# Gated units made by VectorE from PSUM between convolution taps, and TensorE's order moved up

## The chip, the cores and the metric

The kernel runs on one core of a Trainium2 chip. The time is the device time of one execution in microseconds; the core's engines are TensorE (PE), VectorE (DVE), ScalarE (ACT), GpSimd (POOL) and SyncE (SP), which issues most DMAs.

## What is computed

One decoder block on 512 tokens and 16 learned meta tokens, 1024 channels, all in float32. The part that the change touches:

```python
hn = rmsnorm(h, norm1_g[i]); proj = hn @ w_in[i]
q, k, v, og, dlow, glu, gates = jnp.split(proj, IN_OFFSETS, axis=-1)
log_a = log_sigmoid(dlow @ w_decay_up[i] + b_decay[i]) / GLA_TAU
o = gla_chunked(q, k, v, log_a)            # gated linear attention, 4 heads
...
u_val, u_gate = jnp.split(glu, 2, axis=-1)
u = u_val * jax.nn.sigmoid(u_gate)         # the gated unit
u = causal depthwise convolution of u, 31 taps, + conv_b[i]
u = jax.nn.silu(layernorm(u, conv_ln_g[i], conv_ln_b[i]))
branch_b = u @ w_pw2[i]
h = h + (g_a * branch_a + g_b * branch_b) @ w_out[i]
y = hier_moe(rmsnorm(h, norm2_g[i]), ...)  # 64 experts, 2 per token
```

## The kernel before

Activations lie transposed, channels on the 128 partitions, in eight blocks of 128 channels. The five engines run programs written out by hand; semaphores alone order them. All weights pass through SBUF in chunks that SP loads.

**Projections in pairs.** TensorE makes 528 columns of a projection (512 tokens and 16 meta tokens) in two PSUM banks of 264, a pair. There are four pairs of banks; pair `u` may be written when pair `u - 4` has been taken (`next_pair`). The order is value and gate of the gated unit for blocks 0 to 7, the low-rank decay product (line 591), key head 0, the four decay products (line 600), key heads 1 to 3. ScalarE takes each pair: it copies the value to `glu_t`, and makes tanh of half the gate (lines 976, 979). POOL makes the unit from both (lines 1181 to 1183: a product, then two sums into `U`) and counts `u_ready`. For each head ScalarE makes relu, abs, exp and ln of the decay, and POOL adds two of these (line 1187, `decay_taken`); ScalarE's head `h` waits for the sum of head `h - 2`, because it reuses its buffers.

**The convolution.** VectorE runs it over `U`, two channel blocks at a time: one `tensor_scalar` for each block (line 1387), then 60 taps (line 1384), each reading `U` and `cv` from SBUF. POOL sums the finished blocks (line 1194). Behind the taps VectorE makes the cumulative sums of the decay (line 1395), subtracts the channel mean that TensorE spreads (line 1400), and, when the variance is known, scales (line 1415) and applies the gated activation with ScalarE.

**Single banks.** Queries, values and gates go into four single banks (`next_single`, lines 620 and 637; the values' chunk `j`, token block `i`). The mean of the conv norm is a matmul of TensorE (line 644) after token block 1 of the second values chunk, its variance (line 653) after that chunk, its spread over the partitions (line 725) before gates projection 2.

**Attention in slots.** 24 gates projections follow, one to a slot; behind each TensorE carries out the slot's list of attention tasks: `lv` (a level of scores in a block of 128 tokens, from an operand that VectorE, ScalarE and POOL make in turn, `e_mul`), `diag`, `kd`, `o` (the output), `S` (the state), `ss` (row sums of squares), `bc` (their spread). Tasks begin in slot 3, two to a slot up to slot 12, then the rest spread evenly. On POOL each slot's tasks stand in the same order, so the power of `ss` (line 1172) and the square of the output at `o` (line 1230) stand ahead of the products of a later `lv` (lines 1219, 1220).

**The experts.** 192 weights of 2 MB stream through ten slots; the first six loads are issued ahead of or during the output projection, loads 6 to 8 when its last chunk has been used, the later ones as slots come free:

```python
used(sp, len(chunks) - 1)
expert_load(6)
...
for m in range(NSLOTS, 3 * NE):
    sp.wait_ge(sem("weights_used"), m - NSLOTS + 1)
    expert_load(m)
```

## Time and profile before

| | us |
|---|---|
| median of 3 runs | 1635.76 |
| lowest, highest | 1635.27, 1637.58 |
| profiled execution | 1636.13 |
| its span | 1634.4 |
| TensorE busy | 1426.1 |
| VectorE, ScalarE, POOL busy | 510.5, 178.5, 310.8 |

The time of an execution is a little more than the span from its first to its last instruction. Busy times are sums over the whole span; what limits a stage has to be read from that stage. The granted clock is TensorE's, as a mean of a stretch (1.00 is 2.4 GHz; the lower level is 1.2 GHz).

### The profile page before, as it was taken

What the parts mean: (1) busy time and instruction counts of PE and PEld (TensorE: products, weight loads), DVE (VectorE), ACT (ScalarE), POOL (GpSimd) and SP (SyncE); (2) the same over time, 40 slices, a digit from 0 to 9 for tenths busy, and PEclk for the clock granted to TensorE, in tenths of its full rate; (3) what the DMA queues carried; (4) which work ended last, traced back from release to release, by engine and by line L of the source; (5) the groups of instructions that cost most, each with busy time, mean ns of one, the idle gap of its engine ahead of it and who ended that gap; (6) DMA issues with size and microseconds to landing.
All of it is one profiled execution on the core that took longest, in us unless ns stands there. A gap on an engine that the chain in (4) does not pass through costs nothing.

```text
span 1634.4 us, 18487 instructions
## 1 busy us (share of the span) xinstructions
PE 1426.1 (87%) x7942; PEld 825.7 (51%) x7942; DVE 510.5 (31%) x906; ACT 178.5 (11%) x328; POOL 310.8 (19%) x260
## 2 busy tenths in 40 slices
PE   8999999999989999999987887887787787787786
PEld 7887544455555446655444444444444444444442
DVE  2789993545543215511111111111111111111114
ACT  3003212211110002000000000000000000000001
POOL 2587203433430000111110010010010010001000
PEclk9999999899999999999999999999999999999999
DMA  6214121111112644999999999999999999999974
GB/s 216 86 70 155 58 97 52 52 52 53 52 52 65 252 167 178 383 419 425 424 424 425 424 424 425 425 425 425 424 426 424 426 424 425 426 425 425 424 317 182
DMA packets 72449, 467.97 MB, mean 286 GB/s; under 512 B 15004, under 2 KB 23512, under 8 KB 48303
## 3 DMA queue, kind: packets, MB, share of 16 engines
q1 hardware_dynamic: 62351, 456.38, 68.0%
q0 software_dynamic: 10000, 10.40, 1.8%
q8 instruction: 63, 1.03, 0.3%
q14 instruction: 19, 0.16, 0.0%
q10 hardware_dynamic: 16, 0.00, 0.0%
HBM read 466.33 MB, written 24.64 MB: 300 GB/s over the span
## 4 chain that ended last, share of the span: by engine, by line
PE 46%; DMA 46%; POOL 3%; DVE 3%; issue 1%; ACT 0%; POOLq 0%; DVEq 0%; ACTq 0%
DMA arena<-w_ed 20%; PE PS L620 15%; DMA arena<-w_eg 15%; DMA arena<-w_eu 12%; PE PS L842 7%; PE PS L554 6%; PE PS L749 3%; PE PS L637 3%; PE PS L857 3%; POOL arena L1181 2%; PE PS L680 2%; PE PS L530 1%; PE PS L713 1%; PE PS L707 0%; PE PS L938 0%
## 5 line engine op out<-in xcount | busy, mean ns | idle before, releaser
L842 PE MATMUL PS<-arena 128*64 128x256 f32 x4096 | 499.6, 395 | 100.7 <-DMA arena<-w_eg 79.9
L842 PEld LDWEIGHTS PS<-arena 128*64 128x64 f32 x4096 | 305.2, 136 | 296.5 <-issue 133.5
L857 PE MATMUL PS<-arena 128*64 128x512 f32 x1024 | 233.2, 596 | 62.6 <-DMA arena<-w_ed 62.6
L620 PE MATMUL PS<-arena 128*128 128x512 f32 x576 | 256.4, 602 | 0.7 <-ACT arena L985 0.7
L1772 DVE COPY arena<-PS 128x256 f32<-128x256 f32 x64 | 27.1, 424 | 536.7 <-PE PS L851 536.5
L1258 POOL DMA_INDIRECT y_rows<-arena,to_rows x62 | 61.9, 999 | 679.1 <-ACT arena L1112 670.4
L620 PEld LDWEIGHTS PS<-arena 128*128 128x128 f32 x576 | 109.7, 193 | 133.3 <-issue 131.3
L857 PEld LDWEIGHTS PS<-arena 128*64 128x64 f32 x1024 | 79.3, 136 | 188.2 <-issue 185.1
L1384 DVE SCALAR_TENSOR_TENSOR arena<-arena 128x512 f32<-128x512 f32 x240 | 169.0, 779 | 0.0
L554 PE MATMUL PS<-arena 128*128 128x264 f32 x608 | 136.0, 386 | 1.2 <-ACTq L1001 1.2
L554 PEld LDWEIGHTS PS<-arena 128*128 128x128 f32 x608 | 115.3, 190 | 21.6 <-ACTq L1001 1.7
L1709 DVE SCALAR_TENSOR_TENSOR arena<-arena,PS 128x256 f32<-128x256 f32 x64 | 26.9, 421 | 242.5 <-ACT arena L1119 242.5
L1119 ACT ACTIVATE arena<-PS 128x256 f32<-128x256 f32 x64 | 24.5, 383 | 622.9 <-PE PS L842 622.9
L1181 POOL TENSOR_TENSOR arena<-arena 128x528 f32<-128x528 f32 x8 | 75.0, 9376 | 49.2 <-ACT arena L979 49.2
L1112 ACT ACTIVATE arena<-PS 128x512 f32<-128x512 f32 x64 | 38.2, 597 | 272.0 <-PE PS L857 265.7
L1250 POOL DMA_INDIRECT arena<-hn_rows,idx_pair x31 | 32.6, 1050 | 159.0 <-PE PS L833 135.2
L749 PE MATMUL PS<-arena 128*128 128x512 f32 x128 | 56.2, 594 | 1.7 <-DVEq L1524 1.7
L637 PE MATMUL PS<-arena 128*128 128x512 f32 x128 | 55.8, 594 | 0.0
L1172 POOL TENSOR_TENSOR arena<-arena 128x1 f32<-128x1 f32 (+2 forms) x18 | 12.3, 682 | 177.8 <-DVE arena L1530 135.4
L1776 DVE TENSOR_TENSOR arena<-PS,arena 128x1024 f32<-128x1024 f32 x31 | 38.0, 1224 | 14.3 <-PE PS L833 14.1
L637 PEld LDWEIGHTS PS<-arena 128*128 128x128 f32 x128 | 24.2, 190 | 31.3 <-issue 30.5
L1459 DVE COPY_PREDICATED arena<-masks,PS 128x512 f32<-128x512 uint8 x32 | 23.5, 733 | 50.8 <-PE PS L680 44.3
(231 smaller groups left out, 918.3 us busy)
## 6 DMA issues: line engine op xcount, KB each, us to landing
arena<-w_eg SPq DMA_DIRECT2D x64, 2048.0 KB, 47.5
arena<-w_eu SPq DMA_DIRECT2D x64, 2048.0 KB, 46.8
arena<-w_ed SPq DMA_DIRECT2D x64, 2048.0 KB, 47.0
arena<-w_in SPq DMA_DIRECT2D x10, 2048.0 KB, 7.8
arena<-w_in SPq DMA_DIRECT2D x8, 1024.0 KB, 9.4
y_rows<-arena SPq DMA_DIRECT2D x8, 512.0 KB, 11.8
arena<-w_pw SPq DMA_DIRECT2D x2, 2048.0 KB, 8.3
arena<-w_out SPq DMA_DIRECT2D x2, 2048.0 KB, 17.2
```

Of the source, the lines that this page charges most:

```text
L554: t = pe.matmul(PS[0:rows, b + hf, 0:HALF], w[:, k, cols], hnT[:, k, HALF * hf:HALF * hf + HALF], start=(k == 0), stop=(k == KT - 1))
L620: t = pe.matmul(PS[:, b, :], w[:, k, P * c:P * c + P], moving[:, k, 0:T], start=(k == 0), stop=(k == KT - 1))
L637: t = pe.matmul(PS[:, b, :], hnT[:, k, P * i:P * i + P], w[:, k, :], start=(k == 0), stop=(k == KT - 1))
L680: m = pe.matmul(PS[:, bank, P * h:P * h + P], ev[:, h, :], ev[:, h, :], start=True, stop=True)
L749: t = pe.matmul(PS[:, b, :], GT[:, k, P * i:P * i + P], w[:, k, :], start=(k == 0), stop=(k == KT - 1))
L842: t = pe.matmul(PS[CAP * g:CAP * g + CAP, bank, 256 * a:256 * a + 256], xv[:, k, col0:col0 + CAP], w[:, k, g], start=(k == 0), stop=(k == ...
L857: t = pe.matmul(PS[CAP * g:CAP * g + CAP, 6 + e, :], hT[e][:, j % 2, j // 2, :], w[:, j, 512 * g:512 * g + 512], start=(j == 0), stop=(j = ...
L1112: act.activation(ysb[e], PS[:, 6 + e, :], ACT.Copy).then_inc(sem(f"y_taken{e}"), 1)
L1181: link(pool.tensor_tensor(g, g, v, ALU.mult))
L1258: pool.indirect_dma_start(y_d, bass.IndirectOffsetOnAxis(ap=to_rows[:, n:n + 1], axis=0), ysb[e], None, bounds_check=4 * T - 1, oob_is_err ...
L1384: m = dve.scalar_tensor_tensor(out=cv[:, d, :], in0=U[:, d, t:t + T], scalar=cw(t, d), in1=cv[:, d, :], op0=ALU.mult, op1=ALU.add)
L1776: dve.tensor_tensor(xT[i % 2], PS[:, 0:2, :].rearrange("p a (k t) -> p (a k) t", k=4), norm2_pk.rearrange("p (k o) -> p k o", o=1).to_broa ...
```

## The change

- **Gated units.** ScalarE no longer copies values; it makes the tanh of the gate alone, in four buffers. POOL's lines 1181 to 1183 are gone. VectorE makes (tanh + 1) * value in three instructions for a block, with the value read from PSUM (`glu`): blocks 0 and 1 before the taps, 2 to 7 between taps at the places of `glu_at`. A value's pair of banks is freed by `u_ready`, all others by `pair_free` (`pair_taken`).
- **Decay.** TensorE makes the low-rank product before value and gate of block 7, and the four decay products in turn with the key projections; ScalarE takes them in that order.
- **Conv norm.** The mean matmul comes one token block of the values earlier, the variance after token block 2, the spread before the first gates projection.
- **Attention.** Tasks begin in slot 2.

```diff
--- before
+++ after
@@ -313,7 +313,7 @@
-        chunk_end = [("pair_done", 4 * n + 4) for n in range(4)] + [("pair_done", 16 + 4 + 5)] + [("single_done", n) for n in (4, 9, 14)]
+        chunk_end = [("pair_done", 4 * n + 4 + n // 3) for n in range(4)] + [("pair_done", 16 + 4 + 5)] + [("single_done", n) for n in (4, 9, 14)]
         chunk_end += [("single_done", 14 + 4 * n + 4) for n in range(10)]
         def conv_done(c):
...
@@ -361,10 +361,10 @@
         s_tasks = [t for t in tasks if t[0] in ("kdm", "lv", "diag", "kd", "ss", "bc")]
         a_tasks = [t for t in tasks if t[0] in ("Sm", "o", "S")]
-        NSLOT = 24
+        NSLOT, FIRST_SLOT = 24, 2
         slots = [[] for _ in range(NSLOT)]
         left = list(tasks)
-        for b in range(3, NSLOT):
+        for b in range(FIRST_SLOT, NSLOT):
             n = 2 if b < 13 else -(-len(left) // (NSLOT - b))
             for _ in range(min(n, len(left))):
                 slots[b].append(left.pop(0))
...
@@ -386,6 +386,16 @@
             use("sgl_act")
         for _ in range(8 + 8):
             use("sgl_dve")
+
+        PAIRS = ["value", "gate"] * 7 + ["low", "value", "gate", "key", "decay", "decay", "key", "decay", "key", "decay", "key"]
+        pair_taken = []
+        for n, kind in enumerate(PAIRS):
+            values = PAIRS[:n + 1].count("value")
+            pair_taken.append(("u_ready", values) if kind == "value" else ("pair_free", n + 1 - values))
+
+        def pair_no(kind, n):
+
+            return [u for u, k in enumerate(PAIRS) if k == kind][n]
         def linker(eng, name):
...
@@ -543,7 +553,8 @@
                 u = pair[0]
                 pair[0] += 1
                 if u >= 4:
-                    pe.wait_ge(sem("pair_free"), u - 3)
+                    s, n = pair_taken[u - 4]
+                    pe.wait_ge(sem(s), n)
                 return 2 * (u % 4)
             def proj528(w, cols, rows=P):
...
@@ -574,35 +585,45 @@
             for a, (r0, n) in enumerate(((0, P), (P, 120), (PB, R_END))):
                 t = pe.transpose(PS[:, 7, r0:r0 + n], prow[0:n, a, :], ident[0:n, 0:n])
             t.then_inc(sem("prm_turned"), 1)
+            def decay_low():
+
+                pe.wait_ge(sem("decay_w_loaded"), 80)
+                b = next_pair()
+                for k in range(KT):
+                    g = 32 * (k % 4)
+                    for hf in range(2):
+                        t = pe.matmul(PS[g:g + 32, b + hf, 0:HALF], wdl[:, k, :], hnT[:, k, HALF * hf:HALF * hf + HALF],
+                                      start=(k < 4), stop=(k >= 4))
+                t.then_inc(sem("pair_done"), 1)
+
+            def decay_up(h):
+                b = next_pair()
+                for hf in range(2):
+                    t = pe.matmul(PS[:, b + hf, 0:HALF], wup[:, P * h:P * h + P], dlow[:, HALF * hf:HALF * hf + HALF],
+                                  start=True, stop=True)
+                t.then_inc(sem("pair_done"), 1)
             for n in range(4):
                 w = chunk_ready(n)
                 for c in range(2):
+                    if n == 3 and c:
+                        decay_low()
                     if n or c:
                         proj528(w, slice(P * c, P * c + P))
                     if c:
                         pe.wait_ge(sem("prm_ready"), 2)
                     proj528(w, slice(256 + P * c, 256 + P * c + P))
-            pe.wait_ge(sem("decay_w_loaded"), 80)
-            b = next_pair()
-            for k in range(KT):
-                g = 32 * (k % 4)
-                for hf in range(2):
-                    t = pe.matmul(PS[g:g + 32, b + hf, 0:HALF], wdl[:, k, :], hnT[:, k, HALF * hf:HALF * hf + HALF],
-                                  start=(k < 4), stop=(k >= 4))
-            t.then_inc(sem("pair_done"), 1)
             w = chunk_ready(C_K)
             proj528(w, slice(0, P))
             pe.wait_ge(sem("dlow_ready"), 1)
-            for h in range(H):
-                b = next_pair()
-                for hf in range(2):
-                    t = pe.matmul(PS[:, b + hf, 0:HALF], wup[:, P * h:P * h + P], dlow[:, HALF * hf:HALF * hf + HALF],
-                                  start=True, stop=True)
-                t.then_inc(sem("pair_done"), 1)
-            for h in range(1, H):
-                proj528(w, slice(P * h, P * h + P))
-            pe.wait_ge(sem("pair_free"), pair[0])
+            decay_up(0)
+            decay_up(1)
+            proj528(w, slice(P, 2 * P))
+            decay_up(2)
+            proj528(w, slice(2 * P, 3 * P))
+            decay_up(3)
+            proj528(w, slice(3 * P, 4 * P))
+            pe.wait_ge(sem(pair_taken[-1][0]), pair_taken[-1][1])
             single = [0]
...
@@ -638,21 +659,19 @@
                     t.then_inc(sem("single_done"), 1)
                     if j and i == 0:
                         meta_values(0)
-                    if j and i == 1:
                         pe.wait_ge(sem("conv_summed"), 8)
                         pe.matmul(PS[:, 6, :], mean_w, conv_sum, start=True, stop=True).then_inc(sem("ln_mean"), 1)
+                    if j and i == 2:
+                        pe.wait_ge(sem("ln_sq_used"), 8)
+                        for a in range(NT):
+                            t = pe.matmul(PS[:, 7, a:a + 1], sq_sum[:, P * a:P * a + P], mean_w[:, 0:1], start=True, stop=True)
+                        t.then_inc(sem("ln_var"), 1)
                 b = next_single()
                 for k in range(KT):
                     g = 32 * (k % 4)
                     t = pe.matmul(PS[g:g + 32, b, :], hnT[:, k, T - 16:T + META], w[:, k, :], start=(k < 4), stop=(k >= 4))
                 t.then_inc(sem("single_done"), 1)
-
-            pe.wait_ge(sem("ln_sq_used"), 8)
-            for i in range(NT):
-                t = pe.matmul(PS[:, 7, i:i + 1], sq_sum[:, P * i:P * i + P], mean_w[:, 0:1], start=True, stop=True)
-            t.then_inc(sem("ln_var"), 1)
-
             n_e, n_s, n_a = [0], [0], [0]
...
@@ -719,14 +738,14 @@
                 n = C_GATES + b // 4
                 if b % 4 == 0:
                     w = chunk_ready(n)
-                if b == 2:
+                if b == 0:
                     pe.wait_ge(sem("ln_diag"), 1)
                     pe.matmul(PS[:, 7, :], ones, view(RST, 512), start=True, stop=True).then_inc(sem("ln_spread"), 1)
                 proj512(w, b % 4, hnT)
                 if b == 0:
                     meta_values(1)
-                if b == 3:
+                if b == FIRST_SLOT:
                     pe.wait_ge(sem("vm_taken"), 2)
                     pe.wait_ge(sem("ln_scaled"), 8)
...
@@ -969,41 +987,45 @@
             def split(t):
                 return t.rearrange("p (a t) -> p a t", a=2)
+            def take_low():
+                u = pair_no("low", 0)
+                act.wait_ge(sem("pair_done"), u + 1)
+                link(act.activation(split(dlow), pair_view(u), ACT.Copy))
+                act.nop().then_inc(sem("dlow_ready"), 1)
+                act.nop().then_inc(sem("pair_free"), 1)
             for c in range(8):
-                if c >= 2:
-                    act.wait_ge(sem("u_ready"), c - 1)
+                if c == 7:
+                    take_low()
+                u = pair_no("gate", c)
+                if c >= 4:
+                    act.wait_ge(sem("u_ready"), c - 3)
                 act.wait_ge(sem("pair_done"), u + 1)
-                act.activation(split(glu_t[c % 2]), pair_view(u), ACT.Copy).then_inc(sem("pair_free"), 1)
-                u += 1
-                act.wait_ge(sem("pair_done"), u + 1)
-                act.activation(split(glu_t[2 + c % 2]), pair_view(u), ACT.Tanh, scale=0.5).then_inc(sem("pair_free"), 1)
-                u += 1
+                act.activation(split(glu_t[c % 4]), pair_view(u), ACT.Tanh, scale=0.5).then_inc(sem("pair_free"), 1)
             def keys(h):
-                nonlocal u
+                u = pair_no("key", h)
                 act.wait_ge(sem("pair_done"), u + 1)
                 act.activation(split(Kf[:, h, :]), pair_view(u), ACT.Copy).then_inc(sem("pair_free"), 1)
-                u += 1
-            act.wait_ge(sem("pair_done"), u + 1)
-            link(act.activation(split(dlow), pair_view(u), ACT.Copy))
-            act.nop().then_inc(sem("dlow_ready"), 1)
-            act.nop().then_inc(sem("pair_free"), 1)
-            u += 1
-            keys(0)
-            act.wait_ge(sem("u_ready"), 8)
-
-            for h in range(H):
+
+            def decay(h):
+                u = pair_no("decay", h)
                 act.wait_ge(sem("pair_done"), u + 1)
                 if h >= 2:
                     act.wait_ge(sem("decay_taken"), h - 1)
                 act.activation(split(glu_t[h % 2]), pair_view(u), ACT.Relu, scale=-1.0, bias=par(R_BD, h))
                 link(act.activation(split(glu_t[2 + h % 2]), pair_view(u), ACT.Abs, scale=-1.0, bias=par(R_BD, h)))
                 act.nop().then_inc(sem("pair_free"), 1)
-                u += 1
                 link(act.activation(glu_t[2 + h % 2], glu_t[2 + h % 2], ACT.Exp, scale=-1.0))
                 act.activation(glu_t[2 + h % 2], glu_t[2 + h % 2], ACT.Ln, bias=1.0).then_inc(sem("decay_logs"), 1)
-            for h in range(1, H):
-                keys(h)
+            keys(0)
+            act.wait_ge(sem("u_ready"), 8)
+            decay(0)
+            decay(1)
+            keys(1)
+            decay(2)
+            keys(2)
+            decay(3)
+            keys(3)
             s = 0
             for h in range(H):
...
@@ -1174,13 +1195,6 @@
             for pos, i in enumerate(ORDER1):
                 n = P if i < NT else META
                 rsqrt(rs[0:n, i:i + 1], "ms_ready", pos + 1, "rs_ready", n)
-
-            for c in range(8):
-                v, g = glu_t[c % 2], glu_t[2 + c % 2]
-                pool.wait_ge(sem("pair_free"), 2 * c + 2)
-                link(pool.tensor_tensor(g, g, v, ALU.mult))
-                pool.tensor_tensor(U[:, c, 30:542], g[:, 0:T], v[:, 0:T], ALU.add)
-                pool.tensor_tensor(U[:, c, 14:30], g[:, T:L], v[:, T:L], ALU.add).then_inc(sem("u_ready"), 1)
             for h in range(H):
                 pool.wait_ge(sem("decay_logs"), h + 1)
...
@@ -1374,10 +1388,24 @@
                 link(dve.tensor_scalar(masks[:, n, :], xf, float(2 * w), None, ALU.is_lt))
+            def glu(c):
+
+                u = pair_no("gate", c)
+                dve.wait_ge(sem(pair_taken[u][0]), pair_taken[u][1])
+                g, b = glu_t[c % 4], 2 * (pair_no("value", c) % 4)
+                for at, a0, n, bank, from_ in ((30, 0, HALF, b, 0), (30 + HALF, HALF, T - HALF, b + 1, 0), (14, T, META, b + 1, T - HALF)):
+                    m = dve.scalar_tensor_tensor(out=U[:, c, at:at + n], in0=g[:, a0:a0 + n], scalar=1.0,
+                                                 in1=PS[:, bank, from_:from_ + n], op0=ALU.add, op1=ALU.mult)
+                m.then_inc(sem("u_ready"), 1)
+            glu_at = {(0, 11): 2, (0, 21): 3, (2, 1): 4, (2, 10): 5, (2, 20): 6, (4, 0): 7}
+            glu(0)
+            glu(1)
             n = 0
             for c in range(0, 8, 2):
                 dve.wait_ge(sem("u_ready"), c + 2)
                 for t in range(TAPS):
+                    if (c, t) in glu_at:
+                        glu(glu_at[c, t])
                     for d in (c, c + 1):
                         if t:
                             dve.wait_ge(sem("conv_taps"), n - 1)
```

VectorE, from the first instruction of the convolution on. Before:

```order
L1387 TENSOR_SCALAR arena<-arena 128x512 x2
L1384 SCALAR_TENSOR_TENSOR arena<-arena 128x512 x60
L1387 TENSOR_SCALAR arena<-arena 128x512 x2
L1384 SCALAR_TENSOR_TENSOR arena<-arena 128x512 x60
L1387 TENSOR_SCALAR arena<-arena 128x512 x2
```

And after, from the unit of block 1 on (line 1397 is the gated unit, 1415 and 1412 are the lines 1387 and 1384 of before):

```order
L1397 SCALAR_TENSOR_TENSOR arena<-arena,PS 128x264
L1397 SCALAR_TENSOR_TENSOR arena<-arena,PS 128x248
L1397 SCALAR_TENSOR_TENSOR arena<-arena,PS 128x16
L1415 TENSOR_SCALAR arena<-arena 128x512 x2
L1412 SCALAR_TENSOR_TENSOR arena<-arena 128x512 x20
L1397 SCALAR_TENSOR_TENSOR arena<-arena,PS 128x264
L1397 SCALAR_TENSOR_TENSOR arena<-arena,PS 128x248
L1397 SCALAR_TENSOR_TENSOR arena<-arena,PS 128x16
L1412 SCALAR_TENSOR_TENSOR arena<-arena 128x512 x20
```

Sixty taps that ran in one row are now split by three instructions for each unit, in the first two channel pairs.

TensorE, from the second values chunk to the first attention task. Before, from token block 1 on (637 values, 644 mean, 648 meta rows, 653 variance, 620 gates; 725, the spread, comes after two gates projections):

```order
L637 MATMUL PS<-arena 128x512 [waits sgl_act]
L637 MATMUL PS<-arena 128x512 x7
L644 MATMUL PS<-arena 128x512 [waits conv_summed]
L637 MATMUL PS<-arena 128x512 [waits sgl_act]
L637 MATMUL PS<-arena 128x512 x7
L637 MATMUL PS<-arena 128x512 [waits sgl_act]
L637 MATMUL PS<-arena 128x512 x7
L648 MATMUL PS<-arena 32x512 [waits sgl_act]
L648 MATMUL PS<-arena 32x512 x7
L653 MATMUL PS<-arena 128x1 [waits ln_sq_used]
L653 MATMUL PS<-arena 128x1 x3
L620 MATMUL PS<-arena 128x512 [waits sgl_act,chunk_loaded2]
```

And after (658 values, 664 mean, 668 variance, 673 meta rows, 744 spread, 641 gates, 652 the meta values' product, 693 the first task):

```order
L664 MATMUL PS<-arena 128x512 [waits conv_summed]
L658 MATMUL PS<-arena 128x512 [waits sgl_act]
L658 MATMUL PS<-arena 128x512 x7
L658 MATMUL PS<-arena 128x512 [waits sgl_act]
L658 MATMUL PS<-arena 128x512 x7
L668 MATMUL PS<-arena 128x1 [waits ln_sq_used]
L668 MATMUL PS<-arena 128x1 x3
L658 MATMUL PS<-arena 128x512 [waits sgl_act]
L658 MATMUL PS<-arena 128x512 x7
L673 MATMUL PS<-arena 32x512 [waits sgl_act]
L673 MATMUL PS<-arena 32x512 x7
L744 MATMUL PS<-arena 128x512 [waits ln_diag,chunk_loaded2]
```

The mean stands ahead of token block 1, the variance ahead of token block 3, and the spread ahead of all gates projections.

TensorE, slot 15 of attention. Before, from behind the slot's projection to the next one (620 gates, 680 `lv`, 689 `ss`):

```order
L680 MATMUL PS<-arena 128x128 [waits e_mul,score_taken]
L680 MATMUL PS<-arena 128x128 x3
L680 MATMUL PS<-arena 128x128 [waits e_mul,score_taken]
L680 MATMUL PS<-arena 128x128 x3
L689 MATMUL PS<-arena 128x1 [waits o_sq,score_taken]
L689 MATMUL PS<-arena 128x1 x7
L620 MATMUL PS<-arena 128x512 [waits sgl_dve,chunk_loaded0]
L620 MATMUL PS<-arena 128x512 x7
```

And after (641 gates, 699 `lv`, 708 `ss`), from the same gates projection on:

```order
L641 MATMUL PS<-arena 128x512 [waits sgl_dve]
L641 MATMUL PS<-arena 128x512 x7
L708 MATMUL PS<-arena 128x1 [waits o_sq,score_taken]
L708 MATMUL PS<-arena 128x1 x7
L699 MATMUL PS<-arena 128x128 [waits e_mul,score_taken]
L699 MATMUL PS<-arena 128x128 x3
L699 MATMUL PS<-arena 128x128 [waits e_mul,score_taken]
L699 MATMUL PS<-arena 128x128 x3
```

The sums of squares of block 1 stood last in their slot, with a projection behind them; they now stand first, with two `lv` tasks behind them.

## Rows read from the trace of the kernel before

**Rows 1.** The chain that ended last, in order of time: start us, us, what.

```profile
105.78 36.09 POOL arena L1181
...
786.36 39.09 DMA arena<-w_ed
```

**Rows 2.** VectorE's timeline, 20 to 300 us: start us, us, engine, line, operation.

```profile
51.76 1.00 DVE L1387 TENSOR_SCALAR arena<-arena 128x512 f32<-128x512 f32 x2 [19.32 <-POOL arena L1183]
52.68 39.84 DVE L1384 SCALAR_TENSOR_TENSOR arena<-arena 128x512 f32<-128x512 f32 x60
...
100.87 39.83 DVE L1384 SCALAR_TENSOR_TENSOR arena<-arena 128x512 f32<-128x512 f32 x60
...
146.26 49.48 DVE L1384 SCALAR_TENSOR_TENSOR arena<-arena 128x512 f32<-128x512 f32 x60
...
238.23 7.61 DVE L1395 TENSOR_TENSOR_SCAN arena<-arena 128x128 f32<-128x128 f32 x20
...
247.33 4.87 DVE L1400 TENSOR_TENSOR arena<-arena,PS 128x512 f32<-128x512 f32 x8 [1.49 <-PE PS L644]
...
279.69 4.87 DVE L1415 TENSOR_TENSOR arena<-arena,PS 128x512 f32<-128x512 f32 x8 [13.87 <-PE PS L725]
```

**Rows 3.** POOL's timeline, 20 to 300 us, the same columns.

```profile
63.06 30.62 POOL L1181 TENSOR_TENSOR arena<-arena 128x528 f32<-128x528 f32 x1 [11.41 <-ACT arena L979]
...
146.38 1.78 POOL L1181 TENSOR_TENSOR arena<-arena 128x528 f32<-128x528 f32 x1
...
154.58 1.61 POOL L1187 TENSOR_TENSOR arena<-arena 128x528 f32<-128x528 f32 x1 [4.12 <-ACT arena L1004]
...
195.16 3.12 POOL L1194 TENSOR_TENSOR arena<-arena 128x512 f32<-128x512 f32 x2 [17.19 <-DVE arena L1384]
...
237.73 3.39 POOL L1194 TENSOR_TENSOR arena<-arena 128x512 f32<-128x512 f32 x2 [39.45 <-DVE arena L1384]
...
249.50 9.73 POOL L1200 TENSOR_TENSOR arena<-arena 128x512 f32<-128x512 f32 x7
```

**Rows 4.** TensorE's timeline, 140 to 300 us.

```profile
145.13 5.51 PE L600 MATMUL PS<-arena 128*128 128x264 f32 x16 [2.32 <-ACTq L989]
...
151.89 21.63 PE L554 MATMUL PS<-arena 128*128 128x264 f32 x96 [1.24 <-ACTq L1001]
...
174.21 27.73 PE L620 MATMUL PS<-arena 128*128 128x512 f32 x64 [0.70 <-ACT arena L985]
...
238.26 1.03 PE L631 MATMUL PS<-arena 128*16 128x512 f32 x2
...
295.50 0.96 PE L674 MATMUL PS<-arena 128*16 128x128 f32 x4 [2.12 <-POOL arena L1211]
```

**Rows 5.** Busy time by stretch; the last three are clock, DMA share, GB/s.

```profile
280.00:300.00 20.00, 17.11 (x43) 8.21 (x42) 16.79 (x30) 9.48 (x15) 7.59 (x8) 0.89 0.28 98
300.00:320.00 20.00, 20.00 (x61) 10.22 (x60) 7.35 (x11) 2.54 (x5) 5.76 (x8) 0.85 0.02 8
460.00:480.00 20.00, 16.74 (x75) 11.77 (x74) 6.88 (x14) 3.45 (x6) 8.78 (x11) 0.91 0.29 106
```

**Rows 6.** ScalarE's timeline, 20 to 200 us.

```profile
48.13 0.61 ACT L979 ACTIVATE arena<-PS 128x528 f32<-128x528 f32 x1 [6.51 <-PE PS L554]
...
154.41 0.68 ACT L999 ACTIVATE arena<-PS,arena 128x528 f32<-128x528 f32 x1
...
159.59 0.68 ACT L999 ACTIVATE arena<-PS,arena 128x528 f32<-128x528 f32 x1
```

**Rows 7.** Instruction groups by form: count, busy us, mean ns, idle before.

```profile
L1230 POOL TENSOR_TENSOR arena<-arena 128x1024 f32<-128x1024 f32 x4 | 7.8, 1952 | 55.1 <-DVE arena L1488 55.1
...
L1493 DVE SCALAR_TENSOR_TENSOR arena<-arena,PS 128x256 f32<-128x256 f32 x12 | 5.0, 476 | 8.4 <-PE PS L713 8.4
```

**Rows 8.** TensorE's timeline inside attention.

```profile
450.94 0.46 PE L707 MATMUL PS<-arena 128*128 128x128 f32 x2 [1.16 <-issue]
...
476.94 3.45 PE L680 MATMUL PS<-arena 128*128 128x128 f32 x16 [3.26 <-POOL arena L1220]
```

4 lines of the change are left out of this document (1 added, 3 removed).

## Prediction

> **What bounds the kernel now.** I first read the chain of work that ended last, in order of time, to see which engine sets the end in each stage. The reader is to see that its last 850 us are loads of expert weights with a few matmuls between them, from 786.36 on [rows 1]: there the DMA sets the pace. The stream of loads, however, is opened by the front. SyncE issues loads 6 to 8 only when the last chunk of `w_out` has been used, and the later ones as `weights_used` counts up. So whatever the front gains or loses moves the stream and the end one for one, and only the first 650 us need be costed. There the chain is TensorE, but for one piece of 36.09 us on POOL, line 1181 [rows 1].
>
> Second, the timelines of the engines between 40 and 300 us, one by one. VectorE takes 39.84 us for the sixty taps of a channel pair, 0.66 us each, but 49.48 us in the third pair, beside POOL's work [rows 2]. POOL's product of line 1181 takes 30.62 and 36.09 us where it was asked for in the middle of a tap run [rows 1, 3]; each ended 1.2 us after the run of taps (52.68 + 39.84 and 100.87 + 39.83 [rows 2]). From 146.38 to 195.16 POOL asked 11 times during taps, the four decay sums of line 1187 among them, and was served each time after the one tap that was running [rows 3]. So TensorE has 2.32 us idle before its decay product, is slowed in it (5.51 us for 16 matmuls), and has 1.24 us idle behind it [rows 4].
>
> Third, the waits before attention and the granted clock. TensorE is idle for 2.12 us before the first attention matmul at 295.50 [rows 4], and the clock, at its full level of 2.4 GHz before, was at the lower one of 1.2 GHz for part of the next microseconds: means of 0.89 and 0.85 in two stretches of 20 us [rows 5].
>
> **The change part by part.** *A, projections.* From 145.13 to the start of the query projections at 174.21 are 29.1 us, and 2.3 of idle stand ahead. The work in it, at the 0.225 us per matmul of the row at 151.89 (21.63 for 96), is 16 + 96 matmuls, 25.2 us; the 0.70 for the last key copy stays [rows 4]. What goes is 29.1 + 2.3 - 25.9 = **5.5 us**, if no new wait comes in. Value pairs are now freed by VectorE's products between the taps. Each stands at or ahead of the moment at which TensorE wants its bank: the product of block 6, the latest, comes about 45 taps into the second pair's run, near 123, and its bank is wanted again near 135. ScalarE needs 5.2 us for a head's decay (154.41 to 159.59) [rows 6]; heads 0 and 1 are done at about 153, before the second key projection ends, so it keeps up. Queries start at 168.7.
>
> *The price on VectorE.* Eight products of 264, 248 and 16 columns, one operand from PSUM. The trace has no such shape; the nearest is 476 ns for 256 columns [rows 7]. I take 1.1 us for the three with their wait, between 0.8 (the time overlaps as taps do) and 1.4 (no overlap and a semaphore each). The second gate is ready at 48.13 + 0.61 [rows 6], so taps begin at 49.9 instead of 51.76 [rows 2]. Four pairs of 1.00 + 39.84 and six more products end at 219.8. POOL's four decay sums and its first channel sums still push in between; the third pair paid 49.48 - 39.84 = 9.6 for 11 such operations [rows 2, 3], and I take 9.5. Taps end at 229.3, not 238.23 [rows 2].
>
> *B, conv norm.* The mean matmul stands right behind the small product that ended at 239.3 [rows 4], now 233.8. Its sums end 2.9 us behind the taps (237.73 + 3.39) [rows 3], now 232.2: no wait, 1.6 us to spare. Scans take 7.61, and from the first centring at 247.33 to the last sum of squares at 259.23 are 11.9 us [rows 2, 3]; the variance's data is there at 248.8, TensorE two projections of 6.9 after the mean, at 248.5: it waits **0.4 us**. VectorE, ScalarE and POOL need 295.50 - 279.69 = 15.8 us from the spread matmul to the first attention operand [rows 2, 4]. That matmul now ends at 259.7, so the operand stands at 275.5. TensorE wants it after three projections instead of four, at 295.5 - 5.5 - 2.1 - 6.9 + 0.4 = 281.4. The idle **2.1 us** go.
>
> *C, clock.* Of the 0.11 x 20 + 0.15 x 20 = 5.2 us that the lower clock cost around 300 us [rows 5], some lay in idle time. With no idle stretch ahead I take **4.5 us** back (bounds 0, if the short new wait does the same, and 5.2).
>
> *D, attention tasks.* All move one slot ahead to slot 12; from 13 on, three to a slot, the last two slots as before. Two of the groups become worse. The row sum of squares of block 1 (`ss`) stood last in slot 15 and now stands first, with a level task behind it that must wait for POOL's power and products. Where block 2 has this order today TensorE idles 3.26 us and its next 16 matmuls take 3.45, the granted clock being 0.91 in that stretch [rows 5, 8]: 3.3 + 1.8 = 5.1 us. Block 2 keeps that stall. In slot 18 `o2 S2 lv` now stand in one row: POOL squares the output first (1.95 us [rows 7]) and then makes the level's operand; I estimate 1.8 us beyond what the state product covers. Against it, `o2` comes first in its slot and loses its wait of 1.16 [rows 8]. Sum **-5.7 us**, between -1.5 and -8.
>
> Sum: 5.5 + 2.1 - 0.4 + 4.5 - 5.7 = **6.0 us**. The profiled execution took 1636.1 us, 1.7 more than its span and 0.4 more than the median of the three runs. 1636.1 - 6.0 is 1630.1; against the median, **1629.8 us**.
>
> **Rivals.** *1, POOL starved.* The decay sum of head 0 is asked for at about 148, in the middle of a tap run that began with POOL idle, as in the two starved cases. ScalarE may not start head 2 before it is there, and behind head 2 stand head 3, the last two key copies and TensorE's queries. It decides from 156.6 on (168.2 less two heads of 5.2 and two copies of 0.6). If POOL is served at the end of the third pair's run, 178.9, queries start at 191.9 and the time is 1653; if only after the last run, 40.8 more, 1694. For it: behind block 7's product VectorE has taps alone to run for 80 us, so that no idle time opens for POOL as it did today between the runs. Against it: the same four sums, during taps of the same channel blocks, were served at once today [rows 3]. What sets the two starved requests apart I can't tell from the rows; both fell in taps of channel blocks 0 to 3. The Trainium skill ("SBUF — State Buffer", section "Who interferes with whom") has a VectorE instruction with two SBUF inputs and a GpSimd one that reads SBUF block each other for one whole instruction. By that rule this rival would not exist and the time would be the forecast; the row of 36.09 us over some fifty taps disagrees with it, the eleven others agree.
>
> *2, VectorE becomes the bound.* The taps have only 1.6 us to spare ahead of the mean matmul; each further microsecond is one on TensorE. Were they to end at 238.2 as today, TensorE would wait 7.3 us and lose about 4 to the lower clock: 1641. For it: VectorE is busy without a break from 50 us. Against it: it takes 9 us of extra work or contention.
>
> *3, nothing comes out*, because the loads set the end whatever the front does: 1636. Against it, the gate at the last chunk.
>
> **Chances.** Forecast 0.68, rival 1 0.18 (0.08 at 1653, 0.10 at 1694), rival 2 0.12, rival 3 0.02. The forecast's own range is 1625 to 1634.5, from the bounds of C and D. The range takes in rival 2 and leaves rival 1 out: **1624 to 1642**. 0.2% is 3.3 us, about what a measurement tells from no change. Faster than that 0.60 (nearly all of the forecast's), same 0.17, slower 0.23.
>
> **What would show it.** A: no idle on TensorE between 120 and 168, the four decay sums under 2 us each. Price: products of about 0.4 us, taps end near 229. B: mean matmul unwaited, variance waiting under 1 us, first attention matmul near 281. C: granted clock 1.00 around it. D: a new idle of about 3 us behind the first sum of squares after it, and a short one at the last block. Wrong it would be by a decay sum that lasts tens of microseconds, by an idle at the mean matmul, or by half clock from the short waits.

## Result and profile after

| kernel | executions | median, us | lowest to highest |
|---|---|---|---|
| before | 4 | 1635.59 | 1635.27 to 1637.58 |
| changed | 4 | 1655.07 | 1652.32 to 1658.05 |

The ratio is 1.0117, 95% interval 1.0095 to 1.0138: slower by 1.2%, 19.5 us. In three of the five later series the kernel before had part of its executions at 1660 to 1665 as well; the ratios are taken against the others, and those long executions are looked at in the experiments b1 to b3.

The profiled execution of the changed kernel took 1653.54, span 1651.8. Its first projections began 1.9 us later than in the trace shown ahead, for reasons outside the change (a later trace of the same kernel, e5, has 0.3); later moments carry that offset.

TensorE's timeline between 140 and 310 us (start us, us, engine, line, operation, idle before):

```profile
144.58 1.94 PE L602 MATMUL PS<-arena 128*128 128x264 f32 x8
146.36 7.28 PE L565 MATMUL PS<-arena 128*128 128x264 f32 x32
...
162.38 7.28 PE L565 MATMUL PS<-arena 128*128 128x264 f32 x32
192.79 7.68 PE L641 MATMUL PS<-arena 128*128 128x512 f32 x14 [23.13 <-ACT arena L1008]
...
259.20 1.13 PE L664 MATMUL PS<-arena 128*128 128x512 f32 x2
...
273.90 0.95 PE L668 MATMUL PS<-arena 128*128 128x1 f32 x8
...
306.33 0.60 PE L693 MATMUL PS<-arena 128*16 128x128 f32 x4
```

The projections run without a break (the 2.32 and 1.24 us of [rows 4] are gone), and then TensorE stands for 23.13 us ahead of the queries, which it waited for 0.70 before [rows 4]. It waits for the last key copy on ScalarE. ScalarE's timeline shows what that waits for:

```profile
181.28 0.70 ACT L1015 ACTIVATE arena<-PS,arena 128x528 f32<-128x528 f32 x1 [25.55 <-POOL arena L1201]
...
192.15 0.59 ACT L1008 ACTIVATE arena<-PS 128x528 f32<-128x528 f32 x1
```

Head 2 of the decay waits 25.55 us for POOL's first decay sum. POOL's timeline, and VectorE's under it:

```profile
149.82 32.80 POOL L1201 TENSOR_TENSOR arena<-arena 128x528 f32<-128x528 f32 x2 [135.43 <-ACT arena L1019]
186.64 1.38 POOL L1201 TENSOR_TENSOR arena<-arena 128x528 f32<-128x528 f32 x1 [4.03 <-ACT arena L1019]
192.32 1.39 POOL L1201 TENSOR_TENSOR arena<-arena 128x528 f32<-128x528 f32 x1 [4.29 <-ACT arena L1019]
```

```profile
50.70 0.83 DVE L1397 SCALAR_TENSOR_TENSOR arena<-arena,PS 128x264 f32<-128x264 f32 x3 [13.26 <-ACT arena L1003]
51.57 1.00 DVE L1415 TENSOR_SCALAR arena<-arena 128x512 f32<-128x512 f32 x2
...
140.19 39.84 DVE L1412 SCALAR_TENSOR_TENSOR arena<-arena 128x512 f32<-128x512 f32 x60
179.94 2.96 DVE L1415 TENSOR_SCALAR arena<-arena 128x512 f32<-128x512 f32 x2
...
230.06 7.59 DVE L1423 TENSOR_TENSOR_SCAN arena<-arena 128x128 f32<-128x128 f32 x20
260.44 1.88 DVE L1428 TENSOR_TENSOR arena<-arena,PS 128x512 f32<-128x512 f32 x3 [22.79 <-PE PS L664]
```

The first sum is asked for at 149.82 and ends at 181.2, 1.2 us after the sixty taps of the third pair (140.19 + 39.84 = 180.0). That is what [rows 3] show of line 1181 at 63.06. The row 260.44 shows that VectorE, which had been the tight engine, now waits 22.79 us for the mean, which TensorE makes late.

TensorE's busy time by stretch (stretch, its length, us busy, and in the last three columns clock, DMA share and GB/s):

```profile
180.00:200.00 20.00, 7.21 (x14) 0.61 0.00 0
280.00:300.00 20.00, 20.00 (x59) 1.00 0.30 105
300.00:320.00 20.00, 19.23 (x64) 1.00 0.11 28
```

Behind the long wait the granted clock is at the lower level for a while: the query projections' first 64 matmuls take 29.14 us (a piece of the chain of waits) instead of 27.73 [rows 4]. Around 300 us, where it was 0.89 and 0.85 [rows 5], it is 1.00.

### The profile page after: what moved, and what is told of

It is laid out like the page before. It is cut to its first block, busy times and chain, and to the rows that moved or that the text cites. A ratio compares the mean times of both kernels' runs of the same rounds, so it can differ in the third digit from the quotient of the medians.

```text
span 1651.8 us, 18475 instructions
## 1 busy us (share of the span) xinstructions
PE 1422.6 (86%) x7942; PEld 824.0 (50%) x7942; DVE 512.9 (31%) x930; ACT 173.8 (11%) x320; POOL 251.8 (15%) x236
## 4 chain that ended last, share of the span: by engine, by line
PE 47%; DMA 46%; POOL 3%; DVE 2%; ACT 1%; issue 1%; POOLq 0%; SPq 0%; DVEq 0%; ACTq 0%
DMA arena<-w_ed 19%; PE PS L641 15%; DMA arena<-w_eg 14%; DMA arena<-w_eu 12%; PE PS L565 7%; PE PS L861 7%; PE PS L768 3%; PE PS L658 3%; PE PS L876 3%; POOL arena L1201 2%; PE PS L699 2%; PE PS L540 1%; PE PS L726 0%; PE PS L957 0%; PE PS L961 0%
## 5 line engine op out<-in xcount | busy, mean ns | idle before, releaser
L876 PE MATMUL PS<-arena 128*64 128x512 f32 x1024 | 236.6, 603 | 62.8 <-DMA arena<-w_ed 62.8
L1201 POOL TENSOR_TENSOR arena<-arena 128x528 f32<-128x528 f32 x4 | 35.6, 8900 | 143.7 <-ACT arena L1019 143.7
```

The costliest lines, as they stand in the source:

```text
L876: t = pe.matmul(PS[CAP * g:CAP * g + CAP, 6 + e, :], hT[e][:, j % 2, j // 2, :], w[:, j, 512 * g:512 * g + 512], start=(j == 0), stop=(j = ...
L1201: pool.tensor_tensor(Bf[:, h, :], glu_t[h % 2], glu_t[2 + h % 2], ALU.add).then_inc(sem("decay_taken"), 1)
```

## Experiments

Two theories to begin with. The first: the starved sum is the whole loss, and a sum is starved when its run of taps began with POOL idle (history). The second: the loss comes elsewhere, or starvation goes by operands or place.

**e1, own buffers.** Heads 2 and 3 no longer share buffers with heads 0 and 1.

```diff
+        relu_t = glu_t
...
-                if h >= 2:
-                    act.wait_ge(sem("decay_taken"), h - 1)
-                act.activation(split(glu_t[h % 2]), ..., ACT.Relu, ...)
-                link(act.activation(split(glu_t[2 + h % 2]), ..., ACT.Abs, ...))
+                act.activation(split(relu_t[h]), ..., ACT.Relu, ...)
+                link(act.activation(split(Bf[:, h, :]), ..., ACT.Abs, ...))
...
-                pool.tensor_tensor(Bf[:, h, :], glu_t[h % 2], glu_t[2 + h % 2], ALU.add)...
+                pool.tensor_tensor(Bf[:, h, :], Bf[:, h, :], relu_t[h], ALU.add)...
```

> Change: each head's decay has buffers of its own (the linear part in its own quarter of glu_t, the log part in place in Bf), so ScalarE starts heads 2 and 3 without waiting for POOL's decay sums. Starvation theory: POOL's first decay sum is still asked for near 150 and still ends near 181, 1.2 us after the third pair's run of taps, but nothing of the projections waits for it; the query projections start near 170.5 (168.7 of the forecast plus the start that lies 1.8 us later) instead of 192.8, and the time is 1655.1 - 22.3 = 1633, between 1629 and 1638. Rival, the loss is not in that wait (POOL's starvation only fills time that TensorE or ScalarE would lose anyway, in the projections or later): queries start earlier but the time stays at 1650 or more.

Measured 1629.45 (1627.82 to 1630.95, 6 executions), ratio to the kernel before 0.9959 (0.9943 to 0.9974). The sum is still starved; the queries start at 167.99. **Starvation costs nothing where nobody waits for it, and it was the whole loss.** From the first projection to the queries this trace takes 149.3 us and the changed kernel's 171.7: 22.4 of the 25.6 us, and the slower query matmuls are 1.4 more. Why the time is 3.5 below the 1633 expected stays open: the trace began 2.4 us earlier than the changed kernel's, but e5's trace of the changed kernel began 1.7 earlier too and took 1655.17.

**e2 and e3, extra sums.** Both put eight sums on POOL ahead of the decay sums; e2 has `4 * TAPS - 1` in the wait, e3 `4 * TAPS + 4`.

```diff
+            pool.wait_ge(sem("conv_taps"), 4 * TAPS - 1)
+            for _ in range(8):
+                link(pool.tensor_tensor(conv_sum, view(QE, 512), view(QE + 512, 512), ALU.add))
             for h in range(H):
                 pool.wait_ge(sem("decay_logs"), h + 1)
```

> Change: POOL makes eight more sums of 128x512 (zeros, into a buffer not yet in use), asked for from the last but one tap of the second pair's run on, so that POOL is at work when the third pair's run of taps begins near 140. The extra sums are work that the reference doesn't have; the output is not touched by them. History theory (a run of taps that begins while POOL asks alternates with it, one that begins with POOL idle keeps it out to its end): the extra sums take about 1.4 us each, the decay sum asked for near 150 is served in under 3 us, and the time falls to about 1635 to 1640. Rival, what counts is which run or which operands: the extra sums or the decay sum last to the end of the run near 180, and the time is 1653 or more.

> Change: the same eight extra sums on POOL, but asked for four taps after the third pair's run has begun, near 143. The extra sums are work that the reference doesn't have; the output is not touched by them. History theory: the first extra sum lasts from about 143 to the end of the run near 181, some 38 us; the decay sum comes behind all eight near 190, queries start near 203 and the time is near 1664. Rival, starvation needs something else than a request in the middle of a run (the first request after a long idle, the decay sum's own operands): the extra sums take 1.4 us each from 143 on and the time is below 1645.

Measured 1634.82 and 1638.34, one execution each. POOL's timeline of e2:

```profile
135.24 12.58 POOL L1201 TENSOR_TENSOR arena<-arena 128x512 f32<-128x512 f32 x8 [122.23 <-DVE arena L1415]
148.33 1.87 POOL L1204 TENSOR_TENSOR arena<-arena 128x528 f32<-128x528 f32 x1 [0.51 <-ACT arena L1019]
153.76 1.47 POOL L1204 TENSOR_TENSOR arena<-arena 128x528 f32<-128x528 f32 x1 [3.56 <-ACT arena L1019]
159.44 1.49 POOL L1204 TENSOR_TENSOR arena<-arena 128x528 f32<-128x528 f32 x1 [4.21 <-ACT arena L1019]
166.39 22.74 POOL L1204 TENSOR_TENSOR arena<-arena 128x528 f32<-128x528 f32 x1 [5.46 <-ACT arena L1019]
```

and of e3:

```profile
140.28 13.46 POOL L1201 TENSOR_TENSOR arena<-arena 128x512 f32<-128x512 f32 x8 [126.92 <-DVE arena L1415]
153.81 3.35 POOL L1204 TENSOR_TENSOR arena<-arena 128x528 f32<-128x528 f32 x2
```

e2 did what history expected, until its last row: the fourth sum, in the same run, is starved for 22.74 us. And in e3 the request at 140.28, in a run that began with POOL idle for over 120 us, is served; it falls in the run's third tap. **The history theory fell**; that starvation goes by operands fell too, as the same sums are served here.

**e4 and e12, an instruction of another form between the taps.**

```diff
                         glu(glu_at[c, t])
+                    if (c, t) == (4, 10):
+                        dve.tensor_scalar(view(TH, 512), view(QE, 512), 1.0, None, ALU.mult)
```

In e12 both 512 are 1.

> Change: one VectorE instruction with a single input from SBUF (tensor_scalar, 128x512, zeros into a buffer not in use) stands between the taps of the third pair, ahead of tap 10, near 152, when POOL's decay sum has waited since 150. It adds work that the reference doesn't have; the output is not touched. Theory, an instruction of another form lets POOL in: the decay sum ends near 153 to 154, the later ones are served within a tap or two, queries start near 171 and the time is near 1634. Rival, only the end of a run lets POOL in, whatever stands between: the decay sum still ends near 182 and the time is 1655.

> Change to the changed kernel, without own buffers: one VectorE instruction of another form on a single column (tensor_scalar, 128x1) ahead of tap 10 of the third pair. It is work that the reference doesn't have; the output is not touched. Theory, any instruction of another form lets a starved request in, its size does not matter: the decay sum asked for near 149 ends near 154, queries start near 169 to 170, time 1629.5 to 1633, at a price of 0.1 us of VectorE. Rival, only an instruction of some length does (that of e4 took 0.42 us): 1654.

e4 took 1632.47 (one execution), e12 1629.56 (1628.12 to 1631.76, 12 executions; ratio 0.9960, 0.9950 to 0.9970). VectorE's and POOL's timelines of e12:

```profile
150.60 0.15 DVE L1410 TENSOR_SCALAR arena<-arena 128x1 f32<-128x1 f32 x1
150.66 31.01 DVE L1414 SCALAR_TENSOR_TENSOR arena<-arena 128x512 f32<-128x512 f32 x42
```

```profile
148.31 3.54 POOL L1201 TENSOR_TENSOR arena<-arena 128x528 f32<-128x528 f32 x1 [135.27 <-ACT arena L1019]
153.81 1.75 POOL L1201 TENSOR_TENSOR arena<-arena 128x528 f32<-128x528 f32 x1 [1.96 <-ACT arena L1019]
159.49 1.76 POOL L1201 TENSOR_TENSOR arena<-arena 128x528 f32<-128x528 f32 x1 [3.93 <-ACT arena L1019]
166.44 16.40 POOL L1201 TENSOR_TENSOR arena<-arena 128x528 f32<-128x528 f32 x1 [5.19 <-DVE arena L1414]
```

One column of another form, 0.15 us, at 150.60, and the sum that had waited since 148.31 ends at 151.85. The fourth, 5.19 us after the third, is starved again, but nobody waits for it. That one small instruction, without new buffers, gives back 25 us. (No run puts a short instruction of the taps' own form there, so whether the form or only the break counts is not shown.)

**e5, e6 and b1, the kernels again.** e5 and e6 are the changed kernel and the kernel before, unedited; b1 is the kernel before with the edit of e1.

> The changed kernel itself, unchanged, six more times. In the last call the kernel before took 1635 in five of eleven executions and 1660 to 1663 in six, and no run of a tap that began under contention or not tells the starved requests apart any more. Chance theory: whether ScalarE's request to POOL falls at a bad moment of VectorE's tap pitch (275 to 442 ns behind the start of a tap, where all seven starved requests so far lie) is decided anew in each execution; then the changed kernel also has executions near 1631, between one and five of the six, and the profile shows a decay sum under 4 us in those. Rival, its starvation is fixed by its order: all six between 1651 and 1660.

> The kernel before, unchanged, with a profile of its own. Chance theory: it again has executions near 1635 and near 1661, and where the profiled one is near 1661, a decay sum of line 1187 lasts 20 us or more and the query projections start some 25 us later than 174.2. Rival: the long executions come from somewhere else (loads of weights, the clock), and the projections in a profiled long execution end where they did at 1635.

> The kernel before, with the buffers of experiment e1 alone: each head's decay has its own, and ScalarE waits for no decay sum. Chance theory: a starved decay sum costs it nothing, so all executions lie within 1632 to 1640 and none near 1660. Rival, the long executions of the kernel before have another cause: some of the six are near 1660 again. By the forecast's sum e1 (1629.5) should be 6 us below this one, so 1635.5.

e5: 1654.43 (1653.63 to 1655.17, 4 executions), ratio 1.0112 (1.0096 to 1.0127); all four long like the first four, so chance is out for the changed kernel. e6: 1635.57 (1633.61 to 1636.68, 11), without the long executions that were expected; b1: 1635.73 (1634.23 to 1639.21, 11), as expected. But in this series the kernel before had no execution near 1660 at all, so they decide nothing about those. e1, in another series, lies 6.3 below b1.

**e7, the moment in the pitch.** Thirteen probes in e1, each a wait for `conv_taps`, 0 to 11 empty instructions and one sum.

```diff
+            for at, delay in [(6, 1), (17, 0), (28, 2), ..., (130, 8)]:
+                pool.wait_ge(sem("conv_taps"), at)
+                for _ in range(delay):
+                    link(pool.nop())
+                link(pool.tensor_tensor(conv_sum, view(QE, 512), view(QE + 512, 512), ALU.add))
```

> Change: e1 (own buffers) and thirteen extra sums of 128x512 on POOL (zeros, into a buffer not in use), each asked for when a given tap has ended, behind 0 to 11 empty instructions of POOL, so that the requests fall at different moments of VectorE's pitch of 662 ns. The extra sums are work that the reference doesn't have; the output is not touched by them. Phase theory: with no empty instruction the request falls some 160 ns behind the start of a tap and is served after that tap; with more of them it moves on, and those that fall between about 275 and 442 ns last until VectorE's next instruction of another form or longer (a product, at most 13 us away, or the end of the run), while those before and behind that stretch are served after one tap. Rival, what counts is the engine that releases the request (ScalarE for the starved ones, VectorE's taps for those served): all thirteen are served after one tap.

The time was 1637.28 (one execution). POOL's timeline, six of its rows:

```profile
77.37 4.08 POOL L1202 TENSOR_TENSOR arena<-arena 128x512 f32<-128x512 f32 x1 [5.55 <-POOLq L1201]
84.36 1.43 POOL L1202 TENSOR_TENSOR arena<-arena 128x512 f32<-128x512 f32 x1 [2.90 <-POOLq L1201]
92.85 3.89 POOL L1202 TENSOR_TENSOR arena<-arena 128x512 f32<-128x512 f32 x1 [7.06 <-POOLq L1201]
101.32 1.33 POOL L1202 TENSOR_TENSOR arena<-arena 128x512 f32<-128x512 f32 x1 [4.59 <-POOLq L1201]
108.30 3.99 POOL L1202 TENSOR_TENSOR arena<-arena 128x512 f32<-128x512 f32 x1 [5.65 <-POOLq L1201]
...
148.43 37.39 POOL L1202 TENSOR_TENSOR arena<-arena 128x512 f32<-128x512 f32 x1 [4.23 <-POOLq L1201]
```

The first two fall 434 and 435 ns behind the start of a tap, the fourth and fifth 532 and 533; each time one is served and one is starved. **The moment does not decide.** The pause of POOL ahead of the request (last column) sorts these five: 2.90 and 4.59 served; 5.55, 5.65 and 7.06 starved. It isn't the whole rule either: the last row is starved after 4.23, and e3's request was served after 126.92. The rival fell as well: these starved requests follow VectorE's own taps.

**e9 and e10, the decay sums tied to taps.** e9 has the added wait behind the sum's own, e10 ahead of it.

```diff
                 pool.wait_ge(sem("decay_logs"), h + 1)
+                pool.wait_ge(sem("conv_taps"), (142, 150, 158, 168)[h])
```

> Change to the changed kernel, without own buffers: each of the four decay sums on POOL waits for one thing more, the end of a certain tap (the 142nd, 150th, 158th and 168th) that comes within about a microsecond behind the sum's own data, so that the request falls some 160 ns behind the start of a tap. Phase theory: all four are served in under 2 us, ScalarE waits about a microsecond at most, queries start near 171 instead of 192.8, and the time is 1629.5 to 1632. Rival, the moment within the pitch does not matter: the first sum again lasts until about 181 and the time is 1655.

> Change: e9 with the two waits of each decay sum in the other order, so that the instruction itself waits for the tap. In e9 the wait for the tap was carried out ahead of the instruction, the request fell 226 ns behind a tap's start and was starved. Theory of e7 (a request is starved if VectorE has run seven or more taps since POOL last contended, unless it falls about 150 to 164 ns behind a tap's start, where all 18 requests with a long pause ahead that were served lie): the first sum's request now falls near 160 ns, all four sums are served in under 2 us, queries start near 171, time 1629.5 to 1632.5. Rival, POOL's first request after a long pause is starved wherever it falls in the pitch when it is for the decay sum: 1655 again.

Both expectations missed: 1655.14 (1652.25 to 1655.38, 5 executions) and 1654.04 (1653.39 to 1655.22, 4). The requests fell 226 and 160 ns behind a tap's start and lasted 30.16 and 30.23 us. This ended the theory of the moment. The requests that had been served there after a long pause had another reason: their tap was the last ahead of an instruction of another form, or, as at 140.28 in e3, the third of its run.

**e11 and b2, the count of taps.** e11 has seven pairs of probes, at taps (4, 9), (26, 32), (46, 53), (68, 76), (86, 95), (106, 116) and (128, 135). b2 gives the kernel before a later first request:

```diff
+                if h == 0:
+                    link(act.activation(split(glu_t[h % 2]), pair_view(u), ACT.Relu, ...))
                 act.activation(split(glu_t[h % 2]), pair_view(u), ACT.Relu, ...)
```

> Change: e1 (own buffers) and seven pairs of extra sums of 128x512 on POOL (zeros; work that the reference doesn't have, the output is not touched). The first of a pair waits on a tap itself and is served (near 160 ns). The second is asked for near 230 ns behind a tap's start, when VectorE has run 3, 4, 5, 6, 7, 8 and again 5 taps back to back since the first. Theory: the seconds with 3 to 6 taps last under 2 us, those with 7 and 8 last until the next product or the end of the run, 3 us and more. Rival, only the moment in the pitch counts: at 230 ns all of them are starved, those with 3 to 6 taps too.

> Change to the kernel before: ScalarE makes the linear part of head 0's decay twice (the same values), so that POOL's first decay sum is asked for 0.7 us later, seven taps after POOL's last work instead of six. Theory: it is then starved like that of the changed kernel, to the end of the third pair's run near 188; queries start near 200.5 instead of 174.2 and all executions take 1659 to 1664, which is also where the kernel before itself had part of its executions on two chips. Rival, the extra instruction costs what it lasts and no more: 1636 to 1637.

POOL's timeline of e11, some of its seconds:

```profile
55.72 1.62 POOL L1203 TENSOR_TENSOR arena<-arena 128x512 f32<-128x512 f32 x1 [2.71 <-DVE arena L1417]
...
89.68 1.62 POOL L1203 TENSOR_TENSOR arena<-arena 128x512 f32<-128x512 f32 x1 [4.03 <-DVE arena L1417]
...
121.89 5.59 POOL L1203 TENSOR_TENSOR arena<-arena 128x512 f32<-128x512 f32 x1 [5.35 <-DVE arena L1417]
...
137.83 6.26 POOL L1203 TENSOR_TENSOR arena<-arena 128x512 f32<-128x512 f32 x1 [6.02 <-DVE arena L1417]
...
151.97 1.63 POOL L1203 TENSOR_TENSOR arena<-arena 128x512 f32<-128x512 f32 x1 [4.03 <-DVE arena L1417]
```

The time was 1637.53 (one execution). From here on taps are counted from the first that starts behind POOL's last work, the one running at the request among them. Seconds in the fourth, sixth and sixth tap are served, those in the eighth and ninth starved, all near 246 ns behind a tap's start. (Two firsts came out otherwise than planned, starved at 68.72 and 100.93, in the fifth tap behind a product; two pairs are lost with them.) b2, the sharpest test, took 1662.89 (1661.43 to 1664.92, 5 executions), ratio 1.0163 (1.0149 to 1.0176). Its POOL:

```profile
156.30 35.43 POOL L1189 TENSOR_TENSOR arena<-arena 128x528 f32<-128x528 f32 x2 [4.85 <-ACT arena L1006]
```

In the kernel before the same sum is asked for after a pause of 4.12 us, in the sixth tap, and takes 1.61 [rows 3]; here after 4.85, in the seventh, and the first of the two takes 33.98. **0.7 us of extra work on ScalarE costs 27 us.** The kernel before stood one tap from the same loss.

**b3, b1 once more.**

> b1 again (the kernel before with a buffer for each head's decay), in case this chip is one on which the kernel before has executions near 1660. Theory: there these come from a starved first decay sum, which b1 does not wait for, so that b1 has none: all within 1632 to 1640. Rival: b1 has them too. If the kernel before shows none here, it tells nothing new.

1635.99 (1632.93 to 1637.98, 11 executions). The kernel before again had no long ones in this series (15 executions), so this tells nothing new. That its executions at 1660 to 1665, elsewhere 6 of 11, 5 of 9 and 17 of 29, are the loss of b2 fits in size (1661 to 1665) and in the one tap of room; no trace of such an execution was taken, and it stays open.

**e8, e13 and e14, the attention's slots.** e8 and e14 are e1 with `FIRST_SLOT` 3; e13 is e1, beside e14 in one series.

```diff
-        NSLOT, FIRST_SLOT = 24, 2
+        NSLOT, FIRST_SLOT = 24, 3
```

> Change: e1 (own buffers) with the attention tasks one slot later, FIRST_SLOT 3, as the kernel before has them; nothing else. Forecast's term D says that moving them ahead saves 5.7 us (1.5 to 8), with the new stalls already in it: this kernel takes 1629.5 + 5.7 = 1635.2, between 1631 and 1637.5. Rival, what is gained by the earlier start is given back by the new waits in slots 15 and 18 in full: 1629.5, within 1.5.

The expectation of e8 had the sign of term D turned round: the forecast has it as a loss, so that e8 should have been at 1623.8.

> e1 again (own buffers, attention tasks from slot 2), on one chip with e14. Forecast's term D is a loss of 5.7 us (1.5 to 8) from moving the tasks one slot ahead; the expectation of e8 had its sign the wrong way round. In the traces of e1 and e8 TensorE's first matmul behind the routing comes 401.2 and 394.9 us behind the start of the queries, a loss of 6.3. By term D: this kernel 1629.5 and e14 1623.8; by the medians of the two chips so far 1629.5 and 1626.8.

> e8 again (own buffers, attention tasks from slot 3), on one chip with e13: by term D of the forecast 5.7 us below e13, by the traces 6.3, by the medians of the two chips so far 2.7. Rival, the routing and the loads behind it give part of the gain back: 2 to 4 us below e13.

e8: 1626.79 (1624.48 to 1627.19, 5 executions), ratio 0.9944 (0.9930 to 0.9957). e13: 1629.44 (1627.08 to 1632.13, 12), ratio 0.9918 (0.9876 to 0.9961); e14: 1625.96 (1624.19 to 1627.23, 12), ratio 0.9909 (0.9872 to 0.9946). These two ratios don't follow from the medians: against 1636.8, the median of the kernel before's 12 executions under 1640 in this series, they would be 0.9955 and 0.9934; the cause of the gap is not known. By the medians of e13 and e14, 12 executions each in one series, moving the tasks one slot ahead loses 3.5 us, and **e14, 10.8 us under that median, beats both**. TensorE in e13:

```profile
168.53 27.73 PE L642 MATMUL PS<-arena 128*128 128x512 f32 x64 [0.70 <-ACT arena L1009]
...
233.54 1.12 PE L665 MATMUL PS<-arena 128*128 128x512 f32 x2
...
248.24 1.05 PE L669 MATMUL PS<-arena 128*128 128x1 f32 x8
...
280.77 0.60 PE L694 MATMUL PS<-arena 128*16 128x128 f32 x4
...
411.21 3.75 PE L700 MATMUL PS<-arena 128*128 128x128 f32 x16 [3.26 <-POOL arena L1233]
...
449.80 1.13 PE L700 MATMUL PS<-arena 128*128 128x128 f32 x8 [1.43 <-POOL arena L1233]
...
463.71 2.05 PE L700 MATMUL PS<-arena 128*128 128x128 f32 x8 [3.33 <-POOL arena L1233]
```

and in e14:

```profile
439.81 0.46 PE L727 MATMUL PS<-arena 128*128 128x128 f32 x2 [1.16 <-issue]
465.81 3.56 PE L700 MATMUL PS<-arena 128*128 128x128 f32 x16 [3.27 <-POOL arena L1233]
...
504.09 2.04 PE L712 MATMUL PS<-arena 128*128 128x512 f32 x2 [2.58 <-DVE arena L1438]
```

## Why the prediction was wrong, step by step

**The step that failed is A's "if no new wait comes in".** The forecast let POOL's decay sum be served as [rows 3] showed it. It was starved, queries started at 192.8 instead of 168.7 (1.9 of that the late start), and their first 64 matmuls took 1.4 us more. Rival 1 had mechanism, place and price: the third pair's run ending at 178.9 (measured 180.0), queries at 191.9 (192.79), time 1653 (1655.07). I gave it 0.08, since the same sums had been served "at once today". What I missed is how long the taps had run unbroken when the request came; for line 1187 the pause ahead of it, the bracket at a row's end, tells it. It was asked for 4.12 us after POOL's last work and one starved request after 11.41 [rows 3]; POOL's timeline of the kernel before has 4.76 for the other:

```profile
105.78 36.08 POOL L1181 TENSOR_TENSOR arena<-arena 128x528 f32<-128x528 f32 x1 [4.76 <-ACT arena L979]
```

So these rows put the limit between 4.12 and 4.76. The change takes the products off POOL, and so its first decay sum comes with no POOL work for 135 us, in the fifteenth tap of a run that nothing has broken. The channel blocks that I named as the only common trait had nothing to do with it.

The other steps are read in e13, where the starved sum is harmless:

- *A otherwise:* queries at 168.53 (168.7 forecast), no idle ahead but the 0.70. ScalarE's heads and the banks freed by products held nothing up. (By the code the product of block 6 comes after 38 taps, not about 45; nothing hung on it.)
- *Price on VectorE:* three products are 0.83 us, and in the changed kernel's trace VectorE waits 1.5 us in all ahead of three of the six blocks made among the taps: 1.1 a block with the wait, as taken. Taps end at 228.3 in e13 and 230.1 after (229.3).
- *B:* mean at 233.5 (233.8), unwaited; the variance at 248.2 doesn't wait (0.4 forecast); first attention matmul at 280.8 (281.4), the 2.1 us gone.
- *C:* clock 1.00 in both stretches in the changed kernel's trace and in e13, but 0.91 in one of them in e1, e5 and e14. And b3's trace, whose order is that of the kernel before, has 0.95 and 0.96 there, 1.8 us by the forecast's own sum where the trace read had 5.2. So 4.5 us is what one pair of traces gives, not a constant.
- *D:* the new stall is 3.26 us of idle and 3.75 for 16 matmuls (5.1 with its slowed work, as forecast), the one in the later slot 1.43 (1.8), and the 1.16 of `o2` is gone. Against the sum of 5.7 the time shows 3.5: from the start of the queries to the start of the output projection (line 769) e13's trace takes 400.4 us and e14's 396.6, and a part of the gap is that e14's own later rows are slower (2.58 idle and 2.04 where e13 has 2.23 and 1.10). In sign and place it was right, in size 2 too much.
- *Sum:* without starvation 1629.4 was measured, twice, where 1629.8 was forecast. That it is so close is luck: the forecast's terms without D make 11.7, and e8 and e14, which leave D out, lie only 9.4 and 10.8 us under the kernel before in their series; D took 3.5 instead of 5.7.
- *Rival 2* (VectorE the bound) did not come: in e13 POOL's sums behind the taps end at 231.1, and the mean at 233.54 has no idle ahead of it. *Rival 3* (loads hide it) is refuted by both signs: the changed kernel, whose front is longer, took 19.5 us more, and e1, whose front is shorter, 6 less.

The Trainium skill ("SBUF — State Buffer", section "Who interferes with whom") has a VectorE instruction with two SBUF inputs contend with a GpSimd one that reads SBUF, and whoever issues first keep the shared ports for its whole instruction. Read as a wait of one instruction, that would have all sums here take under 2 us and the changed kernel the forecast's 1629.8, an estimate. The requests served after one tap agree; the 31.36 us from 149.82 and the 1655 disagree, and the measurement decides.

## What to carry to other kernels

Where GpSimd shares SBUF with a long unbroken stream of two-input VectorE instructions, don't ask how long its instruction lasts but whether it gets in at all: let no other engine wait for it (own buffers, e1), or put an instruction of another form into the stream where the request is pending (e12). Taking work off an engine can starve what is left on it. When the same request is served in one place and starved in another, line up the pauses ahead of both before calling it unexplained.

## What the runs showed of the hardware

- In the 19 traces 110 requests of POOL (with POOL idle for over 1 us ahead) fell into taps. 25 fell in the last tap ahead of an instruction of another form and were served after it. Of the rest, those that came in the seventh tap or later (0.66 us each) since POOL or another form last came between were starved until the next instruction of another form, 32 of 32; up to the sixth, 49 of 53 were served after one tap. The four starved among these (in the fifth or sixth) all came when an instruction of another form, not POOL, had broken the stream last.
- The limit is sharp where POOL's own work broke the stream last: 40 of 40 served in the second to sixth tap, 17 of 17 starved in the seventh to tenth. Where only another form had broken it, the limit is less sharp: one request was served in the fifth tap. What the count stands for in the chip stays open, and as all taps last 0.66 us, a number of taps and a time can't be told apart. The moment within the pitch and the operands are excluded (e7, e10, e2), and so is POOL's idle time by itself (e3).
- A 128x1 instruction of another form opens the way as well as a 128x512 one (e12, e4).
